# Retention on TensorE: two gate tiles of the first head moved ahead of its values, three of the last head moved behind its output products

## The edit

The first head runs its gate tiles 0 and 1 ahead of its values, into two banks of their own (`bank[4]` and `bn`), and 2 and 3 at the old place. The last head is taken out of the loop over heads and runs gate tile 0 at the old place, and 1, 2, 3 behind its output products, with the sum of squares in the middle of tile 1. ScalarE's Silus and splits and VectorE's splits and reductions follow that order, and so does the weight stream of the first head. The two heads in the middle keep their order.

```diff
+        def gate_plan(i):
+            if i is None:
+                return {0: None, 1: None, 2: 2, 3: 3}, 4
+            if isinstance(i, int):
+                return {0: 2, 1: 7, 2: 8, 3: 9}, 3
+            return {n: 2 + n for n in range(4)}, 6
...
+        def gates_between(i):
+            return (2, 3) if i is None else (0,) if isinstance(i, int) else (0, 1, 2, 3)
...
 TensorE
-                if i is not None:
+                def gate_pe(n, dst, parts=(range(KT),), beside=none):
+                    b = gate_block(i, n)
+                    pe.wait_ge(lo_ready, b.count(1))
+                    for part in parts:
+                        for k in part:
+                            wh, wl = wtile(b, k)
+                            ins = three(dst[:], [(wh, wl, hx_hi[:, k, :], hx_lo[:, k, :])], k == 0, k == KT - 1)
+                        if k == KT - 1:
+                            ins.then_inc(block_done, 1)
+                        else:
+                            beside(k)
...
+                if i is None:
+                    pe.wait_ge(nf1.root, 1)
+                    for n in range(2):
+                        gate_pe(n, early_banks[n])
+                else:
                     wo_pe(b0 + 4, jy + 2, i, lambda k: before(k, i, HEADS))
                 pe.wait_ge(x_free, before(jx + 2, i, 10))
                 pe.wait_ge(y_free, before(jy + oy + 2, i, 16))
                 pe.wait_ge(rot_p, per_head(i, 2, 2))
-                values_pe(pe, b0 + ob + 4, rbanks, i, 16)
+                values_pe(pe, value_block(i, 0).at, rbanks, i, 16)
...
-                for n in range(4):
...
+                for at, n in enumerate(gates_between(i)):
+                    if at < 2:
+                        pe.wait_ge(rv_l, per_head(i, KEYS, at + 3))
+                    gate_pe(n, take_x(pe, jx + plan[n], i, 10))
...
+                if isinstance(i, int):
+                    gate_pe(1, take_x(pe, jx + plan[1], i, 10), (range(4), range(4, KT)), sum_pe)
+                    for n in (2, 3):
+                        gate_pe(n, take_x(pe, jx + plan[n], i, 10))
+                else:
+                    sum_pe(None)
 
             head_pe(None)
-            with pe.Fori(0, HEADS - 1) as i:
+            with pe.Fori(0, LAST) as i:
                 head_pe(i)
+            head_pe(LAST)
...
 ScalarE
+                if isinstance(i, int):
+                    for n in range(1, 4):
+                        split_hi(act, gate_block(i, n))
+                        ada_load(act, at + 1, i, 8)
+                        at += 1
+                        if n == 1:
+                            head_root()
+                        gate_silu(n)
+                        gated_hi(n - 1)
+                    split_hi(act, gate_block(i, 3).plus(1))
+                    gated_hi(HEADS - 1)
...
 VectorE
+                if i is None:
+                    for n in range(2):
+                        split_lo(dve, gate_block(i, n))
+                        ada_reduce(dve, at, ROW_C2, i, 8)
+                        at += 1
...
                     nc.vector.tensor_tensor(rt[e % 2][:], ro[:, e, :], rstd[:], ALU.mult).then_inc(ry_t, 1)
                     dve.wait_ge(ry_t, per_head(i, HEADS, e + 1))
+                    if last:
+                        dve.wait_ge(x_free, before(jx + plan[e] + 1, i, 10))
                     nc.vector.tensor_tensor(rt[e % 2][:], rt[e % 2][:], rg[:, e, :], ALU.mult).then_inc(ry_f, 1)
+                    if last and e in (0, 1):
+                        split_lo(dve, gate_block(i, e + 2))
+                        ada_reduce(dve, at, ROW_C2, i, 8)
+                        at += 1
                     if e >= 1:
                         gated_lo(e - 1)
+                if last:
+                    split_lo(dve, gate_block(i, 3).plus(1))
                 gated_lo(HEADS - 1)
```

More of the change, by code:

```diff
@@ L296, in program @@
             sem("ctx2_landed"), sem("turned2"), sem("rope_landed"), sem("dec_landed"))
+        early_gate = sem("early_gate")
         rot_p, ro_sum = sem("rot_p"), sem("ro_sum")
@@ L512, in program @@
         UPDATES = [(0, 0), (LT - 1, 1), (1, 0), (LT - 2, 1), (2, 0), (LT - 3, 1)]
-        JX = {"turn": 0, "gates": 8, "q": 16, "merge": 28, "up": 44, "turn2": 88, "ret": 96, "sw0": 96 + 10 * HEADS}
+        JX = {"turn": 0, "gates": 8, "q": 16, "merge": 28, "up": 44, "turn2": 88, "ret": 96, "sw0": 96 + 10 * HEADS - 2}
         JX["cin"] = JX["sw0"] + HT
@@ L537, in head_blocks, with gate_block, value_block @@
             return ((B_RET, JX["ret"], JY["ret"], 0, 0) if i is None else
-                    (B_RET + 12, JX["ret"] + 10, JY["ret"] + 8, 4, 8))
+                    (B_RET + 12, JX["ret"] + 8, JY["ret"] + 8, 4, 8))
+        LAST = HEADS - 2
+        early_banks = [bank[4], bn]
+        def gate_plan(i):
[4 more added lines that the diff above has]
+            return {n: 2 + n for n in range(4)}, 6
+        def gate_block(i, n):
+            b0, _, _, ob, _ = head_blocks(i)
+            return Block(b0 + ob + (4 if i is None and n < 2 else 8) + n, i, 16)
+        def value_block(i, n):
+            b0, _, _, ob, _ = head_blocks(i)
+            return Block(b0 + ob + (6 if i is None else 4) + n, i, 16)
+        def gates_between(i):
+            return (2, 3) if i is None else (0,) if isinstance(i, int) else (0, 1, 2, 3)
         def take_x(pe, job, i=None, per=0):
@@ L939, in head_pe, with sum_pe @@
                     ins.then_inc(block_done, 1)
-                if i is not None:
+                plan, o_at = gate_plan(i)
+                def gate_pe(n, dst, parts=(range(KT),), beside=none):
[9 more added lines that the diff above has]
+                            beside(k)
+                def sum_pe(_):
+                    pe.wait_ge(ro_sum, per_head(i, 2, 2))
+                    nc.tensor.matmul(bn[:], ones[:], std[:], start=True, stop=False)
+                    pe.wait_ge(x_free, before(jx + o_at + 4, i, 10))
+                    nc.tensor.matmul(bn[:], ones[:], rsq[1][:], start=False, stop=True).then_inc(rsum_mm, 1)
+                if i is None:
[3 more added lines that the diff above has]
+                else:
                     wo_pe(b0 + 4, jy + 2, i, lambda k: before(k, i, HEADS))
@@ L944, in head_pe @@
                 pe.wait_ge(rot_p, per_head(i, 2, 2))
-                values_pe(pe, b0 + ob + 4, rbanks, i, 16)
+                values_pe(pe, value_block(i, 0).at, rbanks, i, 16)
                 pe.wait_ge(rot_l, per_head(i, 4, 4))
-                pe.wait_ge(x_free, before(jx + 2, i, 10))
                 for s in range(KEYS):
@@ L955, in head_pe @@
                     ins.then_inc(sc_mm, 1)
-                for n in range(4):
[L957 to L965, removed]
+                for at, n in enumerate(gates_between(i)):
+                    if at < 2:
+                        pe.wait_ge(rv_l, per_head(i, KEYS, at + 3))
+                    gate_pe(n, take_x(pe, jx + plan[n], i, 10))
                 pe.wait_ge(rv_l, per_head(i, KEYS, KEYS))
                 for e in range(HEADS):
-                    dst = take_x(pe, jx + 6 + e, i, 10)
+                    dst = take_x(pe, jx + o_at + e, i, 10)
                     for s in range(KEYS):
@@ L1317, in head_act, with gate_silu, gated_hi, head_root @@
                             rotated_hi(2 + n // 2)
+                plan, o_at = gate_plan(i)
+                def gate_silu(n):
+                    src = early_banks[n] if plan[n] is None else bx[(jx + plan[n]) % 2]
+                    act.wait_ge(block_done, gate_block(i, n).count(1))
+                    ins = nc.scalar.activation(rg[:, n, :], src[:], ACT.Silu)
+                    ins.then_inc(early_gate if plan[n] is None else x_free, 1)
+                def gated_hi(e):
+                    act.wait_ge(ry_f, per_head(i, HEADS, e + 1))
+                    nc.scalar.activation(ry_hi[:, e, :], rt[e % 2][:], ACT.Copy).then_inc(ry_h, 1)
+                def head_root():
+                    act.wait_ge(rsum_mm, per_head(i, 1, 1))
+                    nc.scalar.activation(std[:], bn[:], ACT.Sqrt, scale=1.0 / L, bias=eps_col[:]).then_inc(rstd_s, 1)
+                at = a0
+                if i is None:
[4 more added lines that the diff above has]
+                        gate_silu(n)
                 for n in range(4):
-                    split_hi(act, Block(b0 + ob + 4 + n, i, 16))
-                    ada_load(act, a0 + n + 1, i, 8)
-                act.wait_ge(block_done, Block(b0 + ob + 7, i, 16).count(1))
+                    split_hi(act, value_block(i, n))
+                    ada_load(act, at + 1, i, 8)
+                    at += 1
+                act.wait_ge(block_done, value_block(i, 3).count(1))
                 for t in range(KEYS):
                     nc.scalar.activation(rv_hi[:, t, :], rbanks[t][:], ACT.Copy).then_inc(rv_h, 1)
[L1324 to L1328, removed]
+                for first, n in enumerate(gates_between(i)):
```

(72 more changed lines are left out.)

## The computation

```python
def retention_output(o, g, w_o):
    bsz, nh, L, dv = o.shape
    o = o * lax.rsqrt(jnp.mean(o * o, axis=-1, keepdims=True) + EPS)
    o = o.transpose(0, 2, 1, 3).reshape(bsz, L, nh * dv).astype(g.dtype)
    return (jax.nn.silu(g) * o) @ w_o

def retention_mixer(ax, ac, w_qkvg, w_o, row, col, with_ctx_out):
    ...
    qx, kx, vx, gx = jnp.split(ax @ w_qkvg, [D, 2 * D, 4 * D], axis=-1)
    qx = rope_2d(heads(qx, RET_QK_DIM), row, col)
    kx = rope_2d(heads(kx, RET_QK_DIM), row, col) * scale
    vx = heads(vx, RET_V_DIM)
    ...
    yx = retention_output(o_f + o_b, gx, w_o)
```

## The kernel as it stood

| what | value |
|---|---|
| time, median of 3 runs | 2486.67 us (2486.28 to 2488.55) |
| span of the profiled execution | 2489.8 us |
| PE busy | 2344.0 us, 94% |
| VectorE (DVE) busy | 1396.7 us, 56% |
| ScalarE (ACT) busy | 868.3 us, 35% |
| PE's share of the chain that ended last | 88% |
| mean granted PE clock | 0.973 |
| retention's first head, values to sum | about 990 to 1079 us of the span |
| retention's last head, scores to projection | about 1440 to 1524 us of the span |

### Its profile

The page is one execution under the profiler, slowest core; times in us unless marked ns, Lnnn a source line. Parts: engine busy times, 40 slices in busy tenths (PEclk is TensorE's granted clock), DMA queues, the critical chain, the costliest instruction groups (busy, mean ns, idle before and its releaser), DMA issues.

```text
span 2489.8 us, 29701 instructions
## 1 busy us (share of the span) xinstructions
PE 2344.0 (94%) x10264; PEld 1879.6 (75%) x10264; DVE 1396.7 (56%) x2054; ACT 868.3 (35%) x1160; POOL 162.7 (7%) x96
## 2 busy tenths in 40 slices
PE   7998889998999997999999987999998998999997
PEld 3887657877888786787877865888886886888885
DVE  4546645648999868475555546655524445333322
ACT  4433223325555333232323233444323223434322
POOL 0000000004666100000000000000000000000000
PEclk9999889999999998999999998999999999999999
DMA  6421105631333642323332321666632322323331
GB/s 261 136 76 43 34 34 161 194 118 59 101 95 96 191 151 78 117 76 104 98 110 83 116 86 52 211 193 189 183 94 68 105 90 68 110 93 101 100 94 51
DMA packets 72935, 274.99 MB, mean 110 GB/s; under 512 B 8096, under 2 KB 8480, under 8 KB 71328
## 3 DMA queue, kind: packets, MB, share of 16 engines
q1 hardware_dynamic: 53424, 199.74, 25.7%
q10 hardware_dynamic: 19440, 74.27, 9.4%
HBM read 271.88 MB, written 2.10 MB: 110 GB/s over the span
## 4 chain that ended last, share of the span: by engine, by line
PE 88%; DVE 6%; issue 3%; ACT 2%; DMA 1%; DVEq 0%; POOL 0%; ACTq 0%; SPq 0%
PE bank L390 82%; PE bank L775 1%; PE bank L853 1%; PE bank L695 1%; DVE rstd L438 1%; DVE rt L1691 1%; DVE hx_lo L446 1%; DVE tnorm L453 0%; DVE rstd L1561 0%; PE bank L801 0%; ACT w_hi L341 0%; DVE rv_lo L1732 0%; PE bank L421 0%; PE bank L423 0%; DMA ident<-in_ident 0%
## 5 line engine op out<-in xcount | busy, mean ns | idle before, releaser
L390 PE MATMUL bank<-hx_hi,w_hi 128*128 128x512 f32 x1792 | 712.1, 397 | 40.1 <-DVE hx_lo L446 35.0
L390 PE MATMUL bank<-hx_lo,w_hi 128*128 128x512 f32 x1792 | 706.4, 394 | 0.0
L390 PE MATMUL bank<-hx_hi,w_lo 128*128 128x512 f32 x1792 | 705.6, 394 | 0.0
L349 DVE TENSOR_TENSOR w_lo<-w_raw,w_hi 128x1024 fp32r<-128x1024 f32 x306 | 374.8, 1225 | 534.3 <-ACT w_hi L341 527.2
L341 ACT ACTIVATE w_hi<-w_raw 128x1024 fp32r<-128x1024 f32 x350 | 369.0, 1055 | 487.5 <-PE bank L390 446.2
L390 PEld LDWEIGHTS bank<-hx_hi,w_hi 128*128 128x128 f32 x1792 | 341.7, 191 | 117.1 <-issue 40.8
L390 PEld LDWEIGHTS bank<-hx_hi,w_lo 128*128 128x128 f32 x1792 | 341.5, 191 | 72.6
L390 PEld LDWEIGHTS bank<-hx_lo,w_hi 128*128 128x128 f32 x1792 | 341.7, 191 | 70.8 <-issue 0.9
L1620 DVE SCALAR_TENSOR_TENSOR bank<-zpad,cols,bank 128x512 f32<-128x512 f32 x352 | 233.8, 750 | 11.3 <-ACT bank L1237 11.1
L390 PE MATMUL bank<-hid_hi,w_hi 128*128 128x512 f32 x528 | 209.3, 396 | 1.5 <-POOL hid_lo L1876 1.5
L390 PE MATMUL bank<-hid_hi,w_lo 128*128 128x512 f32 x528 | 210.4, 399 | 0.0
(11 more groups left out here) (289 smaller groups left out, 2762.2 us busy)
## 6 DMA issues: line engine op xcount, KB each, us to landing
w_raw<-in_wstream SPq DMA_DIRECT2D x350, 512.0 KB, 3.6
ada_raw<-in_ada_nk ACTq DMA_DIRECT2D x128, 512.0 KB, 3.7
ada_w<-in_ada_kn SPq DMA_DIRECT2D x8, 1024.0 KB, 18.8
dec<-in_dec ACTq DMA_DIRECT2D x4, 960.0 KB, 4.8
x_tok<-in_x SPq DMA_DIRECT2D x1, 2048.0 KB, 7.8
dft<-in_dft ACTq DMA_DIRECT2D x1, 2048.0 KB, 7.7
out_x<-out_tok SPq DMA_DIRECT2D x4, 512.0 KB, 2.6
crow<-in_crow SPq DMA_DIRECT2D x3, 512.0 KB, 23.2
```

The lines of the kernel that those rows point to most:

```text
L349: nc.vector.tensor_tensor(w_lo[nb.at % RING][:], w_raw[nb.at % RAW][:], w_hi[nb.at % RING][:].bitcast(F32), ALU.subtract).then_inc(lo_read ...
L390: ins = nc.tensor.matmul(out_ap, s, m, start=first and at == 0, stop=last and at == n - 1)
```

## Expected

TensorE (PE), busy 94% of the span, was taken to bound the kernel. First head 9.0 us plus last head 5 us made 14 us, so 2472.7 us, range 2466 to 2480.

## Measured

Faster: a run takes 0.55% less time than it did.

| | before | after |
|---|---|---|
| time, median of 4 runs each | 2487.61 us (2486.28 to 2493.22) | 2474.14 us (2472.76 to 2475.32) |
| ratio after / before | | 0.9945, 95% interval 0.9931 to 0.9958 |
| span of the profiled execution | 2489.8 us | 2471.3 us (its own time 2473.09 us) |
| PE busy | 2344.0 us | 2336.5 us |
| mean granted PE clock | 0.973 | 0.979 |

The kernel became faster by 13.5 us by the medians. The two spans differ by more, 18.5 us, because the profiled execution of before reached the retention 4.9 us later, though no instruction ahead of it was changed: from 300 to 400 us of the span, for example, its clock was 0.90, after the change 0.95. So the stages are compared from a mark that stands ahead of the first head, the first product of the final norm of the first block (`f_std`).

The account below looks back on a forecast made before the run.

Parts of the forecast that it names:

- First head: Before the first head's values, two gate tiles fill PE's 6.8 us wait and save 2.2 us of half clock: minus 9.0 us.
- Two gate tiles are enough between scores and products: First head: the two gate tiles staying between scores and output products are enough for VectorE's last score tiles; no size given.
- Last head, what was to be had: Behind the last head's output products: 9.5 us of PE waits and about 3.0 us of half clock, 12.5 us in all.
- Last head, what came back: Last head, behind three late gate tiles: about 7 us of waits return, perhaps a short clock drop; net minus 5 us.
- The step that missed: Whole kernel: only idle and slow-clock time at two places of retention can move; no change was counted elsewhere.
- The way to slower: First head's wait stays, last head's 16.3 us of gates run at half clock: about 2498 us; slower given 0.04.

## Review

### Why the prediction was right, and where a step missed

**The main cause.** The kernel went from 2487.6 to 2474.1 us because PE, which bounds it, got matmuls to do in two idle stretches of the retention: about 9.6 us came from the first head and 5.6 us from the last, and 1.5 us went back behind the retention. By these three parts of the two profiles the gain is 13.7 us, the medians differ by 13.5 us; 14 us were forecast, 2472.7 us against 2474.1 us. That the sum is so near is in part luck: the two heads gave 0.6 us each more than forecast, and the rest of the kernel, put at nothing, took 1.5 us.

**First head.** The prediction took 6.8 us of waiting for the rotated keys and 2.2 us of half clock behind it, 9.0 us. Both went, and PE's clock was 1.00 through the stretch. The way from the final norm of the first block to the first head's sum of squares became 9.6 us shorter, 121.1 us. The half us more is the tail of the slow clock before the change, 0.89 in the 5 us behind those that were counted (length, busy time of PE, PEld, DVE, ACT and POOL, then PE's clock):

```profile
995.00:1000.00 5.00, 5.00 (x21) 4.04 (x20) 0.28 (x3) 0.00 (x0) 0.00 (x0) 0.89 0.37 105
```

With this half of the change alone the kernel took 2480.3 us, and the same stretch was 9.4 us shorter than before. With one early gate tile instead of two, a wait of 1.3 us stayed, the clock stayed at 1.00, and the stretch was 1.6 us longer than with two: the gain is idle time filled, and the slow clock that followed it.

**Two gate tiles are enough between scores and products.** That held: PE's waits from the values to the sum are 2.9 us in all, as before (2.8 us without the one for the rotation).

**Last head, what was to be had.** The prediction priced the wait and the half clock at 12.5 us. With VectorE's splits and reductions taken out from between the gated tiles, the way from the first head's sum to the norm behind the retention became 11.8 us shorter than before, with 1.1 us of wait left. So the price was about right.

**Last head, what came back.** The prediction said that VectorE's line of splits and reductions would bring the first gated tile some 3 us after the last gate tile and the others 1.3 us apart, about 7 us of waits in all, perhaps with a short clock drop, net minus 5 us. The first came 2.5 us after, the others after waits of 1.0, 1.1 and 0.8 us: 5.4 us of waits, where the forecast was some 1.5 us too high. The clock drop added about 1.4 us (from 1481.4 to 1486.4 us PE was busy for 4.23 us at a clock of 0.66), where the forecast left 0.5 us for it. The two misses partly cancel, and the stretch became 5.6 us shorter. With this half of the change alone the kernel took 2485.3 us, and the stretch was 7.2 us shorter. That it was VectorE's order, and not the late Silus, was shown by moving that work: the waits fell from 5.4 to 1.1 us with the Silus where they were, and the kernel took 2464.1 us. The change left some 6 us of its own last head's gain on the table.

**The step that missed.** The sum ended at the retention's own projection, as if the rest of the kernel kept its time. It took 1.5 us more from the first product of the norm behind the retention to the end, 963.7 us against 962.2. PE waits 3.1 us ahead of that norm in every kernel here; in the profile of after its clock was down when the norm's two sums ran, and they took 3.8 us to the square root; before, it was 2.8 us, with only part of them slow. The chain that ended last has them before and then after:

```profile
1527.58 1.13 PE bank L421 x2
1528.71 1.69 PE bank L423 x2
```

```profile
1507.56 2.08 PE bank L422 x2
1509.64 1.72 PE bank L424 x2
```

With the last head's part alone the sums took 2.0 us at full clock. Three kernels with the last head's part, each altered in one piece (no early gate tile, only one early gate tile, or the splits moved behind), took 959.4 to 959.8 us here, less than before. So the 1.5 us is nothing that the last head's new order always brings, and whether the change brought it is not shown.

**The way to slower.** The prediction's way to a slower kernel asked for early gate tiles that come too late for the first wait, and for late ones at half clock. Neither came true: the early tiles' weights were ready, since PE went from the key tiles into them with no wait, and the late gate tiles ran at clock 1.00.

### What to carry to other kernels

Where a bounding engine waits for another engine's chain, move work of its own that needs nothing of that chain into the gap, and count the slow clock behind the gap with it: here it was about a quarter of what was to be had in each place (2.2 of 9.0 us and 3.0 of 12.5 us). Then look at what the other engine does in that chain: work that follows the moved tiles (here weight splits and reductions that kept step with them) moves into the chain too, and here it gave back 5.4 us of waits, of which putting it behind the chain took away 4.3 us. One early tile gave 8.0 of the first head's 9.6 us, so size the filler by the wait.

### What the runs showed of the hardware that was not expected

- The clock doesn't fall with each short gap. Behind single waits of 1.3 to 1.5 us it stayed at 1.00. In the last head after the change PE was less than 40% busy from 1475 to 1480 us at clock 1.00, and the clock fell only from 1482 us on, when PE was busy again (0.50 from 1484 to 1486 us). With the last head's part alone, the same code, it fell already between these waits (0.68 from 1495 to 1500 us) and was up behind them, and the stretch from the first head's sum to the norm behind the retention was 1.6 us shorter. So what such gaps cost hangs on where the clock falls too.
- The same gap costs a varying amount. The two sums of the norm behind the retention, after the same wait of 3.1 us, took 3.8 us after the change, 2.8 us before it and 2.0 us in three of the four variants. The stretch from 300 to 400 us, which nothing here touches, had a clock between 0.83 and 0.95 over the profiles of six kernels, and the final norm of the first block was reached between 941.6 and 952.3 us. The Trainium skill, "TensorE: Matmul & The Clock Gate", section "Part 1: The HAM clock gate", says that the count of slow matmuls varies from run to run of one kernel; the clock of these profiles, over instructions that are the same in all six, varies likewise. A difference of a few us between two profiles has to be placed in a stage before it is believed.
